# Reordering the first seven products of each down projection phase over six PSUM banks

### Which function is being tuned?

```python
def _sq_relu_mlp(x, w_up, w_down):
    return jnp.square(jax.nn.relu(x @ w_up)) @ w_down
...
hp = hp + _sq_relu_mlp(_rmsnorm(hp, ln_ffn[l]), w_up[l], w_down[l])
hs = hs + _sq_relu_mlp(_rmsnorm(hs, ln_ffn[l]), w_up[l], w_down[l])
```

### What does the change do?

In the first pair of each down phase the products come in another order, A11 B11, S1 T1, A12 B21, S2 T2, S3 T3, A22 T4, S4 B22, each over all four contraction tiles before the next. They go into six banks (4, 5, 6, 7, 0, 1); only the seventh is accumulated, onto bank 5, after add 2. The adds of the first, fourth and fifth product are spread over four, three and two half tiles of `h` in one instruction each. Pairs 1 to 3 keep their order and banks, with changed waits for clear banks. One wait of GpSimd's sum S3 moves: for pair 1 it waits for five finished blocks of pair 0 instead of three.

```diff
-        PRODUCTS = ((A11, B11, 0), (S2, T2, 1), (S3, T3, 2), (A12, B21, 0), (S1, T1, 1), (A22, T4, 2), (S4, B22, 1))
-        OPENS = (0, 1, 2)
-        READ = {3: 1, 4: 2, 5: 3, 6: 5}
-        CLEAR = {0: 4, 1: 7, 2: 6}
+        FIRST = ((A11, B11, 4), (S1, T1, 5), (A12, B21, 6), (S2, T2, 7), (S3, T3, 0), (A22, T4, 1), (S4, B22, 5))
+        NEXT = ((A11, B11, 0), (S2, T2, 1), (S3, T3, 2), (A12, B21, 0), (S1, T1, 1), (A22, T4, 2), (S4, B22, 1))
         SETS = ((4, 5, 6), (2, 3, 7))
+        PRODUCTS = [FIRST] + [tuple((a_, b_, SETS[p_ % 2][c_]) for a_, b_, c_ in NEXT) for p_ in range(1, QUADS)]
+        OPENS = [range(6)] + [range(3)] * (QUADS - 1)
+        READ = [{6: 2}] + [{3: 1, 4: 2, 5: 3, 6: 5}] * (QUADS - 1)
+        CLEAR = [{}, {2: (1, 4)}, {0: (2, 1), 1: (2, 7), 2: (2, 3)}, {0: (2, 4), 1: (2, 7), 2: (2, 6)}]
...
-        def pe_product(n, i, p, r, ks=range(QUADS)):
+        def pe_product(n, i, p, r):
...
+            nc.tensor.wait_ge(sg("s_lo"), 7 * q + r + 1)
+            if r in CLEAR[p]:
+                back, adds = CLEAR[p][r]
+                nc.tensor.wait_ge(sg("h_new"), 7 * (q - back) + adds)
+            if p == 0 and r == 4:
+                nc.tensor.wait_ge(bank_free, up_bank(n, i, GROUP - 2) + 3)
+            if p == 1 and r == 0:
+                nc.tensor.wait_ge(bank_free, up_bank(n, i, GROUP - 1) + 3)
+            if r in READ[p]:
+                nc.tensor.wait_ge(sg("h_new"), 7 * q + READ[p][r])
...
-                for r in OPENS:
-                    pe_product(n, i, 0, r, range(QUADS - 1))
-                for r in OPENS:
-                    pe_product(n, i, 0, r, range(QUADS - 1, QUADS))
-                for r in range(3, 7):
-                    pe_product(n, i, 0, r)
-                for p in range(1, QUADS):
+                for p in range(QUADS):
                     for r in range(7):
                         pe_product(n, i, p, r)
...
-            if r == 0:
-                v = h[:, 2 * p:2 * p + 2, :].rearrange("p k t -> p (k t)")[:, HALF:4 * HALF]\
-                    .rearrange("p (n c) -> p n c", n=3)
-                product = product.rearrange("p (o c) -> p o c", o=1).to_broadcast([P, 3, HALF])
+            both = h[:, 2 * p:2 * p + 2, :].rearrange("p k t -> p (k t)")
+            if p == 0:
+                v = {0: both, 1: half(b, 1), 2: half(a, 0), 3: both[:, HALF:], 4: b, 5: half(b, 0), 6: half(a, 1)}[r]
+                places = {0: 4, 3: 3, 4: 2}.get(r, 1)
...
             if q:
-                nc.gpsimd.wait_ge(sg("s_lo"), 7 * (q - 1) + 3)
+                nc.gpsimd.wait_ge(sg("s_lo"), 7 * (q - 1) + (5 if p == 1 else 3))
             nc.gpsimd.tensor_tensor(s3, a11, a21, ALU.subtract).then_inc(sg("s_sum"), 1)
```

More of the change, by code:

```diff
@@ L620, in hybrid_step @@
                     AFTER_DOWN[u_ + GROUP * (i_ + 1) + e_] = 7 * QUADS * step_no(n_, i_) + 22 + 2 * e_
-        def pe_product(n, i, p, r, ks=range(QUADS)):
+        def pe_product(n, i, p, r):
             q = QUADS * step_no(n, i) + p
[L625 to L633, removed]
+            _, op, bank_ = PRODUCTS[p][r]
+            nc.tensor.wait_ge(sg("s_lo"), 7 * q + r + 1)
[8 more added lines that the diff above has]
+                nc.tensor.wait_ge(sg("h_new"), 7 * q + READ[p][r])
             b = 7 * p + r
             wh, wl = block_at(b, 0), block_at(b, 1)
-            for k in ks:
+            for k in range(QUADS):
                 if p == 0:
@@ L639, in pe_product @@
                 for e, (a, x) in enumerate(((wh, 0), (wh, 1), (wl, 0))):
-                    mm = nc.tensor.matmul(ps[:, SETS[p % 2][bank_], 0:HALF], a[:, k * P:(k + 1) * P], hid[:, x, op, k, :],
-                                          start=(r in OPENS and k == 0 and e == 0), stop=(k == QUADS - 1 and e == 2),
+                    mm = nc.tensor.matmul(ps[:, bank_, 0:HALF], a[:, k * P:(k + 1) * P], hid[:, x, op, k, :],
+                                          start=(r in OPENS[p] and k == 0 and e == 0), stop=(k == QUADS - 1 and e == 2),
                                           skip_group_check=True)
-            if ks[-1] == QUADS - 1:
-                mm.then_inc(sg("s_used"), 1)
+            mm.then_inc(sg("s_used"), 1)
         def up_bank(n, i, j):
@@ L686, in act_block @@
             q = QUADS * step_no(n, i) + p
-            block = PRODUCTS[r][0]
+            block = PRODUCTS[p][r][0]
             if b >= 8:
@@ L814, in dve_add @@
                 nc.vector.wait_ge(sg("h_new"), 7 * q + r)
-            product = ps[:, SETS[p % 2][PRODUCTS[r][2]], 0:HALF]
+            product = ps[:, PRODUCTS[p][r][2], 0:HALF]
             a = h[:, 2 * p, :]
             b = h[:, 2 * p + 1, :]
-            if r == 0:
-                v = h[:, 2 * p:2 * p + 2, :].rearrange("p k t -> p (k t)")[:, HALF:4 * HALF]\
-                    .rearrange("p (n c) -> p n c", n=3)
-                product = product.rearrange("p (o c) -> p o c", o=1).to_broadcast([P, 3, HALF])
-            else:
-                v = {1: half(b, 0), 2: half(b, 1), 3: half(a, 0), 4: half(b, 1), 5: half(b, 0), 6: half(a, 1)}[r]
+            both = h[:, 2 * p:2 * p + 2, :].rearrange("p k t -> p (k t)")
+            if p == 0:
+                v = {0: both, 1: half(b, 1), 2: half(a, 0), 3: both[:, HALF:], 4: b, 5: half(b, 0), 6: half(a, 1)}[r]
+                places = {0: 4, 3: 3, 4: 2}.get(r, 1)
+            else:
+                v = {0: both[:, HALF:], 1: half(b, 0), 2: half(b, 1), 3: half(a, 0), 4: half(b, 1), 5: half(b, 0),
+                     6: half(a, 1)}[r]
+                places = {0: 3}.get(r, 1)
+            if places > 1:
+                v = v.rearrange("p (n c) -> p n c", n=places)
+                product = product.rearrange("p (o c) -> p o c", o=1).to_broadcast([P, places, HALF])
             nc.vector.tensor_tensor(v, v, product, ALU.add).then_inc(sg("h_new"), 1)
```

### What did one profiled run look like?

The page is one execution under the profiler, slowest core; times in us unless marked ns, Lnnn a source line. Parts: engine busy times, 40 slices in busy tenths (PEclk is TensorE's granted clock), DMA queues, the critical chain, the costliest instruction groups (busy, mean ns, idle before and its releaser), DMA issues.

```text
span 1861.1 us, 34032 instructions
## 1 busy us (share of the span) xinstructions
PE 1699.5 (91%) x13982; PEld 1593.8 (86%) x13982; DVE 1234.8 (66%) x2072; ACT 718.3 (39%) x1333; POOL 452.1 (24%) x443
## 2 busy tenths in 40 slices
PE   6899977799899999999999999688899999999996
PEld 6888845798899999999989998566689999999996
DVE  6599858672558688686873332466655868768695
ACT  5234525332443233232431224566544323323242
POOL 1135300161112222130330000455411222213033
PEclk9999979787999999999999999776799999999998
DMA  7012220100221212212122222111122121221211
GB/s 216 35 58 69 93 69 1 46 4 1 108 72 64 105 69 76 95 58 102 57 92 80 80 80 79 47 49 49 49 92 76 64 100 68 82 89 59 100 65 68
DMA packets 37369, 133.25 MB, mean 72 GB/s; under 512 B 4832, under 2 KB 7856, under 8 KB 36704
## 3 DMA queue, kind: packets, MB, share of 16 engines
q1 hardware_dynamic: 35552, 122.11, 18.8%
q0 software_dynamic: 1088, 6.25, 0.9%
q10 hardware_dynamic: 576, 2.73, 0.4%
HBM read 119.90 MB, written 10.84 MB: 70 GB/s over the span
## 4 chain that ended last, share of the span: by engine, by line
PE 66%; DVE 23%; issue 4%; ACT 3%; DMA 1%; POOL 1%; SPq 1%; POOLq 0%; DVEq 0%; ACTq 0%
PE ps L463 32%; PE ps L640 17%; PE ps L2057 3%; DVE hid L680 3%; DVE wsp L439 2%; DVE cst L756 2%; DVE wst L707 1%; DMA ring<-in_w 1%; PE ps L2513 1%; DVE sq L768 1%; DVE arena L1619 1%; PE ps L2562 1%; DVE best L1621 1%; DVE sq L765 1%; PE ps L1202 1%
## 5 line engine op out<-in xcount | busy, mean ns | idle before, releaser
L463 PE MATMUL ps<-x_hi,wsp 128*128 128x296 f32 x3840 | 695.6, 302 | 21.8 <-DVE wsp L439 16.2
L463 PEld LDWEIGHTS ps<-x_hi,wsp 128*128 128x128 f32 x3840 | 578.0, 189 | 30.3 <-DVE wsp L439 21.9
L463 PE MATMUL ps<-x_lo,wsp 128*128 128x296 f32 x1920 | 418.6, 299 | 0.0
L435 ACT ACTIVATE wsp<-ring 128x1024 fp32r<-128x1024 f32 x136 | 144.0, 1060 | 527.9 <-PE ps L463 473.5
L463 PEld LDWEIGHTS ps<-x_lo,wsp 128*128 128x128 f32 x1920 | 314.6, 190 | 0.0
L640 PE MATMUL ps<-hid,wst 128*128 128x296 f32 x1536 | 231.5, 310 | 33.5 <-issue 19.6
L640 PEld LDWEIGHTS ps<-hid,wst 128*128 128x128 f32 x1536 | 223.1, 198 | 37.7 <-issue 24.5
L439 DVE TENSOR_TENSOR wsp<-ring,wsp 128x1024 fp32r<-128x1024 f32 x136 | 177.0, 1301 | 60.7 <-ACT wsp L435 59.8
L824 DVE TENSOR_TENSOR h<-h,ps 128x296 f32<-128x296 f32 (+1 forms) x224 | 122.7, 548 | 80.2 <-PE ps L640 79.5
L640 PE MATMUL ps<-hid,wsp 128*128 128x296 f32 x1152 | 169.6, 308 | 1.2 <-DVE h L824 1.2
L640 PEld LDWEIGHTS ps<-hid,wsp 128*128 128x128 f32 x1152 | 167.5, 197 | 1.6 <-DVE wsp L707 1.6
(11 more groups left out here) (395 smaller groups left out, 2777.2 us busy)
## 6 DMA issues: line engine op xcount, KB each, us to landing
ring<-in_w SPq DMA_DIRECT2D x200, 512.0 KB, 3.3
arena<-in_shgrn SPq DMA_DIRECT2D x8, 512.0 KB, 3.6
out_hgrn_s<-arena SPq DMA_DIRECT2D x8, 512.0 KB, 2.9
arena<-in_kvpages SPq DMA_DIRECT2D x16, 192.0 KB, 2.5
h<-in_x SPq DMA_DIRECT2D x4, 592.0 KB, 8.6
out_y<-xn SPq DMA_DIRECT2D x1, 2368.0 KB, 7.0
arena<-in_sdelta POOLq DMA_DIRECT2D x1, 2048.0 KB, 8.0
out_delta_s<-arena POOLq DMA_DIRECT2D x1, 2048.0 KB, 7.4
```

Source lines behind the costliest of these rows:

```text
L435: nc.scalar.activation(wsp[:, j % 2, 0, :], ring[:, j % SLOTS, :], ACT.Copy).then_inc(w_hi, 1)
L463: mm = nc.tensor.matmul(ps[:, 2 * (j % 2) + e, 0:HALF], a[:, k * P:(k + 1) * P], b[:, k, e * HALF:(e + 1) * HALF], start=(k == order[0] an ...
```

### How long did it take before?

| | |
|---|---|
| median of 3 runs | 1859.7 us (1858.27 to 1862.5) |
| the profiled execution's own time | 1863.0 us |
| its span in the profile | 1861.1 us |
| TensorE matmul busy | 1699.5 us (91%) |
| VectorE busy | 1234.8 us (66%) |
| ScalarE busy | 718.3 us (39%) |
| GpSimd busy | 452.1 us (24%) |
| matmuls of the down phases (line 640) | 2688, in 8 phases |

### What did the forecast say?

TensorE was taken to set the time around the change. Idles of 30.9 us and slow products of 11.6 us made 42 us; less about 11, a gain of 31 us gave 1829 us, range 1820 to 1843 us.

### What happened to the run time?

New time over old: 0.9866, so faster.

The changed kernel takes 1835.2 us (median of 4 runs, 1834.23 to 1838.73) against 1861.1 us (1858.27 to 1862.59) for the kernel before: 25.9 us less, a ratio of 0.9866 with a 95% interval of 0.9847 to 0.9885. Its profiled execution took 1834.85 us, with a span of 1832.9 us. The two profiled spans differ by 28.2 us, but 2.9 us of that lie ahead of the first down phase (its first matmul starts at 589.00 us instead of 591.90), where nothing was changed. From that matmul to the end the traces differ by 25.3 us.

The account below looks back on a forecast made before the run.

Parts of the forecast that it names:

- The first pair's loss: First pair of each down phase: two idles and slow products that could go, 42 us over eight phases.
- The removal: First pair of each down phase: 42 us of idles and slow products could go, less about 11, or 31 us.
- the two idles: TensorE's waits in a phase's first pair: 11.3 us for late operand halves, 19.6 us called issue, over eight phases.
- one slow product per phase: First pair's fourth product at a clock of 0.54: some 1.45 us lost each time, 11.6 us over eight.
- The second idle: Before the first pair's fourth product: TensorE waits for VectorE's first add, 19.6 us over eight phases.
- What stays in the first pair: Fifth product still waits for the weight block VectorE finishes at about 600.0: 0.7 to 1.5 us per phase.
- VectorE's lateness behind the first pair: VectorE adds longer while it is behind: counted as 0.3 us per phase.
- the longer adds: VectorE's adds over four, three and two places: about 1.2 us more per pair.
- way to a slower kernel: Wider adds beside GpSimd's moved sum hold TensorE into pair two, clock falls longer: 1869 us; slower by over 0.2%, chance 0.03.
- "present" 5.8 us per phase: Loss per down phase before the change, set against some 7 us per phase in the slower case.

### Why was the prediction right: the first pair gained what was named, and VectorE took 17 us back?

The forecast was 1829 us, a gain of 31 us; the measured gain is 25.9 us (1861.1 to 1835.2 us). The main cause is the one that was named: in the first pair of each down phase TensorE no longer stands still for VectorE's late operands and for its first add, and no longer drops to the lower clock there. The first eight products of a phase take 14.30 us instead of 19.59, 42.3 us over the eight phases. Of these 42.3 us, 17.0 are lost again later in the phases, which leaves the 25.3 us by which the traces differ from the first down phase on.

The number is in part luck: two terms were too small, and they pull in opposite directions. The first pair's loss was 9 us larger than counted, and VectorE's lateness behind it 15 us larger. With the loss as forecast and the lateness as measured, the forecast's own sum would have given about 1844 us (42 less 9 less 17, from 1859.7 us), just above its range, which ended at 1843 us.

Point by point. The ordinary phases are all but the fourth, in which VectorE also prepares the next layer.

- The removal was counted as 42 us, from the two idles (30.9 us) and one slow product per phase (11.6 us). It was larger. Eight products with nothing waiting take 13.16 us (measured with GpSimd's sums cut to 16 columns), so the kernel before lost 8 x (19.59 - 13.16) = 51.4 us there, 20.5 us of it beside the two idles. The lower clock reached past the fourth product. In the second phase of the kernel before the granted clock was 0.50 in the fourth product and still 0.89 over the next 7.34 us (stretch; busy us and counts of PE, PEld, DVE, ACT, POOL; clock; DMA share; GB/s):

```profile
705.72:708.82 3.10, 3.10 (x13) 3.10 (x14) 3.10 (x5) 1.31 (x3) 1.28 (x1) 0.50 0.17 42
708.82:716.16 7.34, 7.34 (x50) 7.34 (x49) 4.58 (x9) 2.53 (x4) 4.28 (x3) 0.89 0.31 125
```

- The second idle was put down to VectorE's place in its fixed order: the whole operand work and one weight block come ahead of its first add. That is only part of it. With GpSimd's sums cut to 16 columns, raw weight blocks split in their place and nothing else changed, the kernel before began that add 5.06 us after the phase's first matmul instead of 8.0, the second idle shrank from 2.45 to 1.16 us, the first went, and the kernel took 1818.3 us. So most of the stall was GpSimd's delay of VectorE, and the banks and the order made room for it.
- What stays in the first pair was put at 0.7 to 1.5 us per phase for weight block 4. It is 8 x (14.30 - 13.16) = 9.1 us in all, 1.1 per phase, of which 0.4 to 0.8 us wait directly for that block. The change moved GpSimd's sum S3 out of VectorE's last operands, and VectorE's first add begins 7.2 us after the phase's first matmul instead of 8.0. The forecast had not counted this, and no run has that move alone.
- VectorE's lateness behind the first pair was given 0.3 us per phase, from the longer adds. This is the term that was mis-sized: 17.0 us over eight phases, 2.1 us each. In six of the phases 1.25 to 1.65 us of it is one wait, that of pair 1's fourth product for VectorE's add 7; in the phase before the next layer it is 4.12 us, with a slower 24 matmuls behind it (5.03 instead of 3.5 us, at a clock of 0.66), since two more VectorE instructions (2.19 us) stand there ahead of that add. In the first phase the wait is split, 0.35 us there and 0.79 us before the seventh product of that pair.
- The sum had left out what makes VectorE late. It has no spare time there, and GpSimd's weight sums stretch its instructions: in the second phase three of its weight blocks before add 7 took 1.63, 1.40 and 1.20 us, against 0.69 us alone. With the sums cut to 16 columns, and the adds as wide as ever, all waits of the ordinary phases went, and the changed kernel took 1806.2 us. With the three wider adds cut to one half tile each (their other additions left out) and the sums left as they are it took 1829.2 us. The wider adds are thus the smaller cause. In the traces, over the six ordinary phases that an up phase follows, narrowing them saves 4.9 us. Cutting the sums saves 18.1 us, of which 6.9 us lie in the first eight products and 11.2 us behind them. The two savings overlap and can't be added. The Trainium skill, SBUF — State Buffer, section Who interferes with whom, tells to expect this of two SBUF inputs beside a GpSimd sum. The forecast named GpSimd only in its way to a slower kernel, and put no price on it.
- That way to a slower kernel, VectorE holding TensorE into pair two with GpSimd's moved sum beside it, did happen as a mechanism. It cost 17 us where the gain of the first pair is 42, and the clock fell behind it in one phase only, so the sign held. That way also set its loss against a "present" 5.8 us per phase. The forecast's own terms give 5.3 (42 us over eight phases), and the measured loss was 6.4.
- Which part of the change did it: six banks with the old order, and S3's old wait, gave 1837.9 us, within the spread of the whole change; the new order in three banks, with S3's new wait, gave 1848.9 us. The wait that the banks remove, that of the fourth product for VectorE's first add, was the dearer one, with the lower clock behind it. The forecast had not separated them.
- Freeing the fourth product of pair 1 from its add by a bank of its own gained nothing (1838.6 us): the wait went to the fifth in most phases. A lag of a whole engine is not removed by one dependence. Loosening the order in pairs 0, 1 and 2, with 10 half tiles to add per pair instead of the 13 of the first, the sum S3 moved later still and weight block 4 made earlier, took every wait of the ordinary phases away but one of 0.3 us: 1816.3 us.

What stays open is how the gain of that last kernel divides among its parts: they were run in a row, each on top of the one before, and the changed kernel was tried neither with S3's old wait nor with S3 alone moved later still.

### What carries over to other kernels?

When the engine that sets the time is freed of a wait, its supplier has lost the slack that the wait gave it: add up the supplier's own work, with its stretched instructions as the trace shows them, from there to the next dependence, and expect the difference to come back as a new wait. More banks, or an order in which a product needs an add several products later, buy time against a supplier that is late for a while; freeing one dependence only moves the wait to the next. Sums on GpSimd are not free while VectorE, with both inputs in SBUF, is late: the rows suggest to put them beside VectorE's work on PSUM, or where TensorE does not wait, which was tried here only by moving the sum S3.

### What did the runs show of the hardware that was not expected?

GpSimd's sum of 512 columns and a VectorE instruction with both inputs in SBUF did not share the time but took turns. In the changed kernel's trace 79 of 224 weight blocks began while a sum ran. All but one of them ended about 0.55 us behind the sum that they had met, and they took up to 1.79 us instead of 0.68. The sums S3 that met a running weight block took 1.71 to 1.83 us instead of about 1.3, and ended 1.13 to 1.17 us behind that block. VectorE's adds to one half tile, with one input in PSUM, took 0.45 to 0.47 us inside a sum (51 of them) and outside one (125). The Trainium skill, GPSIMD Engine Reference, section 1. Specifications, lists contention with VectorE instructions "with two SBUF inputs". These rows agree.

TensorE's clock did not follow from the waits alone. With the new order in three banks each phase had a wait of 2.5 to 2.8 us before the fourth product. The granted clock stayed at 1.00 (2.4 GHz) in the next four products of the first phase and was 0.72 in those of the second, behind waits of 2.70 and 2.71 us. The first eight products took 17.4 to 17.7 us in four phases and 18.2 to 19.9 in the other four. The wait before the fifth product is no guide: it was 1.3 us in the four shorter phases and 0.5 to 1.1 us in the four longer ones, where the slowed fourth product had run into it.
